# Early loads behind a gate, modulation products in bursts, and some row projections from split parts

## The diff under test

1. SP issues two weight pieces after the first eight `ada` pieces (before: one), and every piece from the third on waits until 13 of the 16 early `ada` pieces are used (before: no wait for the first six).
2. ACT issues the load of the state `s0` after its first splits instead of before `h`.
3. In a QKV unit the four modulation products stand together at the unit's end.
4. The row projections whose place is in steps 2 to 9 of a group use split parts: 23 of their 56 pieces (3, 7, 7 and 6 in the four groups). ACT and DVE split each of these two steps ahead. POOL copies both parts of the own rows of `h` once more.

```diff
+SPLIT_STEPS = range(2, 10)
+SPLIT_AHEAD = 2
...
+    own_hi, own_lo = (sb(n, [P, KT, R], F32R, at=r_spare + i * D * 4) for i, n in enumerate(("own_hi", "own_lo")))
...
+    rec_split = {pos(MIX_BLOCK[u], k): at for at, u, k in mix if u in MIX_BLOCK and at % STEPS in SPLIT_STEPS}
+    SPLIT = [i for i in range(N_PIECES) if stream[i][0] == WEIGHT and (stream[i][1] in (B_K, B_V) or stream[i][1] >= B_WA or i in rec_split)]
...
+    def parts_ahead(g, step):
+
+        return [part(i) for i, at in rec_split.items() if at == g * STEPS + step + SPLIT_AHEAD]
...
 block_ready(sp, B_V)
-                sp.wait_ge(S["h_split"], KT)
+                sp.wait_ge(S["own_copied"], 3)
...
         for m in range(KT):
             first_ada(m)
-        load(0)
+        for i in range(2):
+            load(i)
         for m in range(KT, 2 * KT):
             first_ada(m)
-        for i in range(1, N_PIECES):
+
+        sp.wait_ge(S["ada_used"], 2 * KT - 3)
+        for i in range(2, N_PIECES):
             load(i)
...
         pool.tensor_copy(own_h[:, :, :], xT[:, :, W0:NS]).then_inc(S["own_copied"], 1)
+        pool.wait_ge(S["h_split"], KT)
+        pool.tensor_copy(own_hi[:, :, :], hn_hi[:, :, W0:NS].bitcast(F32)).then_inc(S["own_copied"], 1)
+        pool.tensor_copy(own_lo[:, :, :], hn_lo[:, :, W0:NS].bitcast(F32)).then_inc(S["own_copied"], 1)
...
             for k in range(KT):
                 qkv_step(pr, k)
-                if k % 2:
-                    early_ada(ADA_PER_UNIT * (pr - KV_UNITS[0]) + k // 2)
...
+            for n in range(ADA_PER_UNIT):
+                early_ada(ADA_PER_UNIT * (pr - KV_UNITS[0]) + n)
...
-                    pe.wait_ge(S["own_copied"], 1)
-                rows_step(pair(u), MIX_BLOCK[u], k, [own_h[:, k, :]], k == 0, k == KT - 1)
+                    pe.wait_ge(S["own_copied"], 3)
+                lhs = (own_hi, own_lo) if pos(MIX_BLOCK[u], k) in rec_split else (own_h,)
+                rows_step(pair(u), MIX_BLOCK[u], k, [t[:, k, :] for t in lhs], k == 0, k == KT - 1)
...
-        act.dma_start(st[:, :, :], A["s0"].rearrange("h k v -> k h v")).then_inc(S["s_in"], 16)
...
         for f in range(2, PARTS):
             split(f)
+
+        act.dma_start(st[:, :, :], A["s0"].rearrange("h k v -> k h v")).then_inc(S["s_in"], 16)
...
-                for f in parts_after(g, i):
+                for f in parts_ahead(g, i) + parts_after(g, i):
                     split(f)
```

More of the change, by code:

```diff
@@ L315, in pos_of_unit, with steps_of @@
         return pos(pr // 4, 2 * (pr % 4) + half)
[L317 to L321, removed]
     def is_qkv(i):
         return stream[i][0] == WEIGHT and stream[i][1] in (B_K, B_V)
-    SPLIT = [i for i in range(N_PIECES) if stream[i][0] == WEIGHT and (stream[i][1] in (B_K, B_V) or stream[i][1] >= B_WA)]
+    def steps_of(units):
+        return [(u, k) for u in units for k in (range(KT) if u in MIX_BLOCK or u[0:3] == "QKV" else (KT - 1,))]
+    V_LAST = max(V_FILL)
+    ALL_STEPS = len(GROUPS) * STEPS
+    fills = [at for at in range(V_LAST + 1, ALL_STEPS) for _ in range(FILL.get(at % STEPS, 0))]
+    assert len(fills) >= len(steps_of(MIX_UNITS))
+    mix = [(at, u, k) for at, (u, k) in zip([at for at, n in V_FILL.items() for _ in range(n)], steps_of(V_UNITS))]
+    mix += [(at, u, k) for at, (u, k) in zip(fills, steps_of(MIX_UNITS))]
+    rec_split = {pos(MIX_BLOCK[u], k): at for at, u, k in mix if u in MIX_BLOCK and at % STEPS in SPLIT_STEPS}
+    SPLIT = [i for i in range(N_PIECES) if stream[i][0] == WEIGHT and (stream[i][1] in (B_K, B_V) or stream[i][1] >= B_WA or i in rec_split)]
     N_SPLIT = len(SPLIT)
     N_KV = 2 * KT
+    N_TAIL = N_KV + len(rec_split)
     def part(i):
         return SPLIT.index(i)
-    RAW0, PART0 = pos(B_Q, 0) + RAW, N_KV + PARTS
+    RAW0, PART0 = pos(B_Q, 0) + RAW, N_TAIL + PARTS
     def ring_places(n, first, old, more):
@@ L372, in used @@
     def used(eng, i):
-        eng.wait_ge(S["w_used"], use_order.index(i) + 1)
+        eng.wait_ge(S["w_used"], i + 1)
     def block_ready(eng, b):
         used(eng, pos(b, KT - 1))
[L381 to L389, removed]
     UNITS = [f"QKV{i}" for i in KV_UNITS] + list(V_UNITS) + list(MIX_UNITS) + \
@@ L413, in parts_after @@
     def parts_after(g, step):
-        return [N_KV + k + PARTS - KT for u, k in mix_at(g, step) if u == "GB" and k + PARTS >= KT]
+        return [N_TAIL + k + PARTS - KT for u, k in mix_at(g, step) if u == "GB" and k + PARTS >= KT]
+    def parts_ahead(g, step):
+        return [part(i) for i, at in rec_split.items() if at == g * STEPS + step + SPLIT_AHEAD]
     def ada_pieces(u):
@@ L1274, in _ @@
                     qkv_out(LAST_CONVS[i - 1])
-        done = [N_KV + PARTS]
+        done = [N_TAIL + PARTS]
         def splits(b, k):
-            end = min(KT * (b - B_WA) + k + N_KV, N_SPLIT)
+            end = min(KT * (b - B_WA) + k + N_TAIL, N_SPLIT)
             for f in range(done[0], end):
```

## The program it belongs to

```python
mod = (silu(c) @ ada_w + ada_b)                    # 6 x 1024 values; two more from final_ada_w
sh1, sc1, gt1, sh2, sc2, gt2 = split(mod, 6)
hn = rmsnorm(x, norm1_g) * (1 + sc1) + sh1
pb, pc, ph, q, k, v, z, a, bb, ga, gb = split(hn @ w_in, ...)
ya = (pb * causal_dwconv(pc * ph, cache_a)) @ w_a_out
q, k, v = silu(causal_dwconv([q, k, v], cache_qkv))
o, s = gated_delta_rule(q, k, v, g(a), beta(bb), s0)   # chunks of 64, a triangular inverse in each
yb = (rmsnorm(o) * silu(z)) @ w_b_out
x = x + gt1 * ((sigmoid(ga) * ya + sigmoid(gb) * yb) @ w_o)
hn = rmsnorm(x, norm2_g) * (1 + sc2) + sh2
x = x + gt2 * (relu(hn @ w_ff1) ** 2 @ w_ff2)
y = rmsnorm(x, final_norm_g) * (1 + scf) + shf
```

## Where the time went without the edit

| what | value |
|---|---|
| time, median of 3 (lowest to highest) | 561.55 us (560.62 to 561.71) |
| the profiled execution's own time | 564.91 us |
| span of its slowest core, core 6 (all cores 549.2 to 563.2) | 563.2 us |
| busy: PE, DVE, ACT, POOL | 494.0, 312.3, 221.3, 68.9 us |
| start, 28 to 42 us: PE busy, clock, DMA share | 5.99 of 14 us, 0.61, 1.01 |
| start, 42 to 56 us: PE busy, clock, DMA share | 4.89 of 14 us, 0.50, 0.69 |
| QKV units, 84 to 112 us: PE busy, clock, DVE busy | 28.00 of 28 us, 1.00, 15.62 us |
| delta rule, 196 to 224 us: PE, DVE, ACT busy, clock | 28.00, 17.40, 5.48 of 28 us, 1.00 |
| delta rule, 224 to 252 us: PE, DVE, ACT busy, clock | 24.53, 14.20, 1.47 of 28 us, 0.88 |
| end, 420 to 563 us: PE, DVE busy, DMA share | 127.49, 124.68 of 143 us, 0.89 |
| `w_lo` on DVE, x104: mean of one | 1221 ns |
| `w_hi` on ACT, x104: mean of one | 1055 ns |
| step of the recurrence on DVE (L1522): mean of one | 418 ns |
| `p` on ACT (L1191): mean of one | 388 ns |

### One profiled run, no edit

One profiled execution on the slowest core, in us unless ns is written; L12 is line 12 of the kernel. 1 busy time (PEld: TensorE's weight loads), 2 busy tenths in 40 slices (PEclk: granted clock), 3 DMA queues, 4 the chain that ended last, 5 costly groups with the idle time before them and its releaser, 6 DMA issues.

```text
span 563.2 us, 11004 instructions; the slowest of 8 cores (549.2 to 563.2 us)
## 1 busy us (share of the span) xinstructions
PE 494.0 (88%) x4693; PEld 302.4 (54%) x4693; DVE 312.3 (55%) x425; ACT 221.3 (39%) x324; POOL 68.9 (12%) x142
## 2 busy tenths in 40 slices
PE   0643999999988999799969999999989779999994
PEld 0411676666656755455554555555655446666662
DVE  0011925545678165542454246312679979999894
ACT  4740527524361120004000120011369467878771
POOL 8400000410003200131004100310011000000000
PEclk9965899999997899799989999997999888999998
DMA  7996365696871098777735696667468999999990
GB/s 217 327 317 218 118 196 175 216 218 227 261 229 54 1 289 283 255 204 228 263 111 155 181 305 175 180 179 236 139 220 260 341 343 315 307 333 328 331 302 28
DMA packets 44550, 127.63 MB, mean 227 GB/s; under 512 B 4936, under 2 KB 15761, under 8 KB 44502
## 3 DMA queue, kind: packets, MB, share of 16 engines
q1 hardware_dynamic: 40484, 121.07, 67.9%
q0 software_dynamic: 2144, 4.53, 3.0%
q10 hardware_dynamic: 1874, 1.33, 0.8%
HBM read 125.97 MB, written 0.94 MB: 225 GB/s over the span
## 4 chain that ended last, share of the span: by engine, by line
PE 58%; DVE 7%; issue 1%; ACT 1%; DVEq 0%; ACTq 0%
PE gp L671 32%; PE dp L671 8%; PE dp L848 4%; DVE w_lo L1358 3%; PE dp L857 3%; PE gp L689 2%; PE dp L907 2%; PE dp L859 2%; PE dp L894 1%; PE dp L882 1%; PE dp L828 1%; PE dp L885 1%; PE dp L871 1%; DVE x_own L1710 0%; DVE tmp L1709 0%
## 5 line engine op out<-in xcount | busy, mean ns | idle before, releaser
L1358 DVE TENSOR_TENSOR w_lo<-raw,w_hi 128x1024 fp32r<-128x1024 f32 x104 | 124.0, 1221 | 51.8 <-ACT w_hi L1103 50.7
L1103 ACT ACTIVATE w_hi<-raw 128x1024 fp32r<-128x1024 f32 x104 | 107.1, 1055 | 46.3 <-DMA raw<-in_w_in 27.5
L671 PE MATMUL gp<-raw,own_h 128*77 128x512 f32 x224 | 113.8, 632 | 3.4 <-DVE mod_sum L1471 3.4
L671 PE MATMUL gp<-hn_hi,w_hi 128*128 128x512 f32 x128 | 56.7, 443 | 2.5 <-DVE hn_lo L1385 2.5
L1522 DVE TENSOR_TENSOR mm<-mm,dp 128x256 f32<-128x256 f32 x36 | 13.7, 418 | 78.0 <-PE dp L859 78.0
L671 PE MATMUL gp<-hn_lo,w_hi 128*128 128x512 f32 x128 | 52.8, 412 | 0.0
L671 PE MATMUL gp<-hn_hi,w_lo 128*128 128x512 f32 x128 | 52.6, 411 | 0.0
L671 PEld LDWEIGHTS gp<-raw,own_h 128*77 128x77 f32 x224 | 29.9, 152 | 40.4 <-issue 34.5
L1191 ACT ACTIVATE p<-dp 128x256 f32<-128x256 f32 x20 | 7.8, 388 | 94.9 <-PE dp L848 94.9
L1410 DVE SCALAR_TENSOR_TENSOR acc<-xp,vecs,acc 128x512 f32<-128x512 f32 x48 | 37.9, 790 | 1.7
L611 POOL TENSOR_TENSOR nb<-at,lvl 128x512 f32<-128x512 f32 x20 | 26.1, 1309 | 77.6 <-DVE at L1507 47.3
(11 more groups left out here) (291 smaller groups left out, 747.4 us busy)
## 6 DMA issues: line engine op xcount, KB each, us to landing
raw<-in_w_in SPq DMA_DIRECT2D x72, 512.0 KB, 5.6
raw<-in_w_ff SPq DMA_DIRECT2D x64, 512.0 KB, 14.6
raw<-in_ada_w SPq DMA_DIRECT2D x32, 512.0 KB, 5.6
ada<-in_ada_w SPq DMA_DIRECT2D x16, 512.0 KB, 17.5
raw<-in_final_ada_w SPq DMA_DIRECT2D x16, 512.0 KB, 5.8
raw<-in_w_a_out SPq DMA_DIRECT2D x8, 512.0 KB, 6.6
raw<-in_w_b_out SPq DMA_DIRECT2D x8, 512.0 KB, 4.7
raw<-in_w_o SPq DMA_DIRECT2D x8, 512.0 KB, 8.5
```

Of the source, the lines that this page charges most:

```text
L671: last = T_.matmul(out, lhs, rhs, start=start and n == 0, stop=stop and n == len(pairs) - 1)
L1103: AC(hi_at[part_place[f]], raw_at[raw_place[i]], ACT.Copy).then_inc(S["hi_done"], 1)
L1358: TT(lo_at[p], raw_at[raw_place[SPLIT[f]]], hi_at[p].bitcast(F32), ALU.subtract).then_inc(S["lo_done"], 1)
```

## Expected

PE was taken to set the time from about 58 us to the delta rule's end; 561.55 - 11 + 3 - 7 - 4 = 542.6 us, with the likeliest case put at 544 us, range 537 to 552.

## On the chip

New time over old: 1.037, so slower.

With the change the kernel takes 582.77 us (median of 4) against 561.63 us for the kernel before on the same chip, a ratio of 1.037 with a 95% interval of 1.0314 to 1.0426: slower. The span of the slowest core went from 563.2 to 582.4 us. Any kernel on all eight cores falls in some executions into a second, slower state (here once, 610.88 us, with granted clocks of 0.80 to 0.82 on cores 4 to 7), so the ratios, and from here on the times, are those of the other executions, and of the one profiled execution in that state only cores 0 to 3 are used.

What follows compares the result with a forecast made beforehand.

Steps and rivals of the forecast that it cites:

- Start: Before the QKV units: moving four ungated pieces and `s0`, 2.6 MB, behind the last `ada` pair saves 4 us.
- Modulation in bursts: In the QKV units: a product costs PE 0.77 us between steps, 0.46 in a burst; 28 products save 7 us.
- Split projections: In the delta rule's groups: a step of six matmuls costs 1.39 us against 1.87 plain; 23 steps save 11 us.
- Waits made by the splits: In the groups: 23 splits, 1.22 us each on DVE and 1.06 on ACT, make waits of 3 us.
- The way to the other side: In the groups, splits between the recurrence's copies and additions delay each inverse step about 1 us: 566 us; slower, chance 0.04.
- The end carries over: After the delta rule: the last stage does the same work with the ring full, so earlier savings move the kernel's end.

## Afterwards

### Why the prediction was wrong

The forecast was 544 us, 3% faster; measured were 582.77 us, 3.7% slower. Main cause: the splits for the row projections were put into the in-order queues of ACT and DVE, in the stretch where the recurrence needs both. DVE's addition for the inverse came to stand behind a split that waited for ACT, and ACT's part of it stood behind copies, a table load and 16 DMA issues. The four groups of the delta rule took 250.2 us instead of 236.9. With ACT's splits put ahead of its other work and the 16 issues moved to an earlier stage, and all splits still made, they took 233.5 us: the order cost 16.7 us. With the projections plain again the whole kernel went from a ratio of 1.037 to one of 1.010. The second cause is the bursts of modulation products, which kept places of the load ring: the QKV units took 121.6 us instead of 114.0.

**Start, forecast 4 us.** The last `ada` pair was to come earlier once 2.6 MB were moved behind it. It did, by 4.1 us on the slowest cores (51.6 to 47.5 us). The first QKV input was ready 2.5 us earlier in the mean of the cores, and 3.9 to 4.7 us earlier in the six further kernels that keep this part. The direction is right, the size about so; no run took the gate out alone.

**Modulation in bursts, forecast 7 us.** The forecast took PE's time alone: a product costs 0.77 us between the QKV steps and 0.46 in a burst, and what shortens PE's work moves the end. The price was right for the burst itself, where four products took 1.85 us; a whole unit became shorter by 0.65 to 1.0 us, some 5 to 6 us in seven units instead of 7. What failed is the step from PE's time to the kernel's: it did not ask what a burst does to the ring of loads. Four of six places are held to a unit's end, then six pieces are issued in 4 us with the weights last. ACT stood 18.7 us at a split for one of them (11.2 before), with the unit's copies behind it, PE waited 5.6 us, and its granted clock in that stretch was 0.82. The QKV units took 121.6 us instead of 114.0: a gain became a loss of 7.6. With the products interleaved again they took 113.8 us, and with the bursts kept and ten places in the ring 105.5 us.

**Split projections, forecast 11 us.** The term was mis-sized. It priced a step at 1.39 us, from runs of many equal matmuls. Between the recurrence's small matmuls a step of six costs 1.54 us, 0.34 less than the plain one; without any splitting on ACT and DVE the groups took 229.5 us against 235.0 for plain projections in the same kernel: 5.5 us.

**Waits made by the splits, forecast 3 us.** This step failed, and it is the one that turned the sign. The forecast added up DVE's and ACT's busy time and found room, "about 60% busy". As built, the splits cost 20.7 us over the same products without splitting (250.2 against 229.5 us). With the order mended it was 4.0 us (233.5 against 229.5); that this is near the 3 forecast is no hit, as the forecast was made for the order as built. And as the products gave 5.5 us and not 11, split projections gain 1.5 us even then (233.5 against 235.0 with plain ones). What the forecast left out is the order within a queue. DVE, idle 40% of the time, still delayed everything behind an instruction that waits, and the splits tied three queues together: PE waits for DVE's addition, that for DVE's split, that for ACT's, that for ACT's own jobs, and, on the load side, for a DMA. The way to the other side was named in the forecast, 1 us in each inverse step; the real form was a few long waits (7.3 us and 6.5 us on DVE, 4.0 and 6.2 us on PE), not a small one in each. A slower kernel was given a chance of 0.04.

**The end carries over.** Forecast as unchanged, and it is: 151.4 us before, 151.2 after, 149.4 to 150.1 us in the other runs.

### What to carry to other kernels

Before moving work to an engine with free time, look at its queue, not its busy share: list what stands ahead of the new instruction, what each of these waits for, and what stands behind it on the critical path. Work done ahead for later belongs before jobs that nobody is waiting for, and DMA issues (mostly 0.27 to 0.37 us each here) are jobs too. And before taking the products of a ring's pieces together, count how many places stay taken meanwhile and what stands behind them in the load queue: with ten places this stage was 8.5 us shorter than before the change, with six 7.6 us longer. A price taken from a long run of equal matmuls is too low for a short group between others (1.39 against 1.54 us).

### What the runs showed that was not expected

A split on DVE can take 2.24 us instead of 1.21. By the source line, `w_lo` after (duration in ns, least, median, most):

```profile
L1369 DVE TENSOR_TENSOR w_lo<-raw,w_hi x127: 1208/1220/2241, 39.0 to 567.2; 128x1024 fp32r<-128x1024 f32 x127
```

The timeline of POOL and DVE after, group 2:

```profile
253.45 1.31 POOL L620 TENSOR_TENSOR nb<-at,lvl 128x512 f32<-128x512 f32 x1
```

```profile
253.62 3.37 DVE L1369 TENSOR_TENSOR w_lo<-raw,w_hi 128x1024 fp32r<-128x1024 f32 x2
```

Two splits take 3.37 us where two alone take 2.4, and the first began 0.17 us after POOL's product of two tiles in SBUF did. The 1.0 us extra is about what POOL's instruction had left. The kernel before had no `w_lo` above 1228 ns; its splits did not fall into the groups' steps. The Trainium skill, page "SBUF — State Buffer", section "Who interferes with whom", states that a DVE instruction with two SBUF inputs contends with a GpSimd instruction that reads SBUF; the same page's section "Summary: rules for kernel authors" adds that the second to issue then blocks until the first is done. The trace agrees with that rule: the extra time is about what the first had left. It also ran the other way: two of POOL's `nb` took 3.40 us after (2.50 before) when a split began just before them.

A pause can cost more than its length, and not the same on every core. In the kernel with the bursts undone, group 2 took 62.7 us on four cores, 65.8 and 66.3 us on two, and 69.7 and 69.9 us on two. All eight had PE's wait of 3.6 to 4.0 us for the addition. Behind it the granted clock was 0.50 for 3.4 us on the four short cores, and for 10.2 us on both long ones. Both long ones also had an earlier idle time of PE, 1.5 and 1.6 us, with 0.50 for 6.8 us behind it. Each of the two middle cores had only one of the two: the core with 66.3 us the 10.2 us, the one with 65.8 us the earlier idle time, 1.7 us, with 0.50 for 3.4 us. Why the cores differ was not found.
